# Output stages: the first router product inside the last projection, and three idle products behind it

### What does this kernel compute?

```python
x = layer_norm(ALPHA * x + mix @ w_o[l], ln_g[l, 0], ln_b[l, 0])   # output stage
# routed_moe(x, ...):
aff = jax.nn.sigmoid((xt @ router_w).astype(jnp.float32))          # 16 logits a token
sel = aff + router_b                                               # best group, then two experts of it
...
y = y + gates[:, e:e + 1] * (h @ w_down[e])                        # for each expert
```

### Which lines change?

The router product of tile 0 is issued in the middle of the last tile's projection, behind the fourth of its eight steps. A product of 128x256 with the identity, into a bank that nobody reads then, stands behind each of the router products of tiles 1 and 2 and behind the turn of tile 3.

```diff
+            def keep_awake(stage):
+                if stage in ("even_out", "odd_out"):
+                    nc.tensor.matmul(banks[5][:, 0:256], ident, x[:, 0, 0:256], start=True, stop=True)
...
                 if n == NT - 1:
-                    route_tile(stage, n - 3)
                     turn_tile(stage, n - 1)
                     route_tile(stage, n - 2)
+                    keep_awake(stage)
                     route_tile(stage, n - 1)
+                    keep_awake(stage)
                     turn_tile(stage, n)
+                    keep_awake(stage)
                     route_tile(stage, n)
...
-                        product(banks[k][:, :], [(lhs[:, t, n * P:(n + 1) * P], w_[:, t, :]) for t in range(KD)])\
-                            .then_inc(out_mm, 1)
+                        for t in range(KD):
+                            mm = nc.tensor.matmul(banks[k][:, :], lhs[:, t, n * P:(n + 1) * P], w_[:, t, :],
+                                                  start=(t == 0), stop=(t == KD - 1))
+                            if half_ == 1 and n == NT - 1 and t == KD // 2 - 1:
+                                route_tile(name, 0)
+                        mm.then_inc(out_mm, 1)
```

### What does the profiler show before the change?

How to read it: one execution, slowest core, us unless ns; L and a number is a source line. 1 busy time by engine, 2 the same in 40 slices (tenths; PEclk the granted TensorE clock), 3 DMA queues, 4 the chain that set the end, 5 groups by cost and what they waited for, 6 DMA issues and landing times.

```text
span 1891.2 us, 24448 instructions
## 1 busy us (share of the span) xinstructions
PE 1838.3 (97%) x10178; PEld 963.7 (51%) x10178; DVE 814.6 (43%) x1830; ACT 439.8 (23%) x937; POOL 94.0 (5%) x119
## 2 busy tenths in 40 slices
PE   8999999999999999999999999999999999999997
PEld 5444478888744446445546333334635546333332
DVE  5756364456578433125535100005687645100005
ACT  4223012232200013125501111113247501111112
POOL 0001000000000000000000200001011000200001
PEclk9999999999999999999998999999999997999999
DMA  4103522222344342200145899996112144899994
GB/s 176 67 23 120 225 76 72 76 89 89 118 174 175 127 177 89 89 1 14 54 172 196 334 425 416 412 400 240 45 45 101 46 167 172 322 423 417 413 404 175
DMA packets 75711, 347.83 MB, mean 184 GB/s; under 512 B 7064, under 2 KB 18344, under 8 KB 63184
## 3 DMA queue, kind: packets, MB, share of 16 engines
q1 hardware_dynamic: 61344, 296.69, 40.4%
q0 software_dynamic: 11232, 38.30, 5.4%
q10 hardware_dynamic: 3024, 11.25, 1.5%
HBM read 322.60 MB, written 23.09 MB: 183 GB/s over the span
## 4 chain that ended last, share of the span: by engine, by line
PE 92%; DVE 4%; ACT 2%; issue 1%; DMA 0%; ACTq 0%; DVEq 0%
PE psum L1440 26%; PE psum L745 22%; PE psum L1048 14%; PE psum L1139 7%; PE psum L993 4%; PE psum L1308 3%; PE psum L1349 2%; PE psum L1324 2%; PE psum L1251 2%; PE psum L1287 1%; PE psum L1422 1%; PE psum L1535 1%; PE psum L757 1%; PE psum L1466 1%; PE psum L1595 1%
## 5 line engine op out<-in xcount | busy, mean ns | idle before, releaser
L1440 PE MATMUL psum<-ring,scratch 128*32 128x512 f32 x3840 | 503.7, 593 | 3.0 <-DVE scratch L2850 1.6
L1440 PEld LDWEIGHTS psum<-ring,scratch 128*32 128x32 f32 x3840 | 140.2, 110 | 281.0 <-issue 272.8
L745 PE MATMUL psum<-ring,xT 128*128 128x512 f32 (+2 forms) x448 | 168.2, 533 | 0.7 <-PE psum L745 0.5
L745 PE MATMUL psum<-xT,ring 128*128 128x256 f32 (+1 forms) x496 | 160.9, 484 | 2.9 <-ACT xT L1713 1.8
L1048 PE MATMUL psum<-xT,ring 128*128 128x256 f32 x704 | 156.7, 380 | 3.3 <-PE psum L1048 2.7
L2848 DVE TENSOR_TENSOR scratch<-psum,scratch 128x512 f32<-128x512 f32 x24 | 16.6, 691 | 305.0 <-PE psum L1440 305.0
L1048 PEld LDWEIGHTS psum<-xT,ring 128*128 128x128 f32 x704 | 132.7, 190 | 25.4 <-issue 7.2
L745 PEld LDWEIGHTS psum<-xT,ring 128*128 128x128 f32 x496 | 93.3, 190 | 67.5 <-issue 60.4
L1440 PE MATMUL psum<-xT,scratch 128*32 128x512 f32 x768 | 127.0, 593 | 0.0
L745 PEld LDWEIGHTS psum<-ring,xT 128*128 128x128 f32 x448 | 79.7, 190 | 85.8 <-issue 77.6
L1048 PE MATMUL psum<-ring 128*128 128x256 f32 x528 | 117.6, 379 | 1.8 <-issue 1.8
(11 more groups left out here) (431 smaller groups left out, 2135.5 us busy)
## 6 DMA issues: line engine op xcount, KB each, us to landing
ring<-in_moe_w_gate SPq DMA_DIRECT2D x28, 2048.0 KB, 10.6
ring<-in_moe_w_up SPq DMA_DIRECT2D x28, 2048.0 KB, 13.3
ring<-in_moe_w_down SPq DMA_DIRECT2D x24, 2048.0 KB, 12.1
ring<-in_w_up SPq DMA_DIRECT2D x11, 2048.0 KB, 7.7
ring<-in_w_down SPq DMA_DIRECT2D x20, 1024.0 KB, 6.5
xT<-in_moe_w_down SPq DMA_DIRECT2D x8, 2048.0 KB, 11.1
expert_rows<-scratch ACTq DMA_DIRECT2D x20, 512.0 KB, 11.0
ring<-in_even_w_in SPq DMA_DIRECT2D x4, 2048.0 KB, 7.8
```

The source lines that it names most:

```text
L745: mm = nc.tensor.matmul(out_, lhsT, rhs, start=(j == 0), stop=(j == len(pairs) - 1))
L1440: mm = nc.tensor.matmul(bank[r, :], lhsT[:, t, r], w_[:, t, c0:c0 + 512], start=(t == 0), stop=(t == nk - 1))
```

### How long did it take before?

| | before |
|---|---|
| time, median of 3 (lowest to highest) | 1888.76 us (1887.88 to 1890.32) |
| profiled execution: time, span | 1892.87 us, 1891.2 us |
| TensorE busy | 1838.3 us, 97% |
| VectorE busy | 814.6 us, 43% |
| ScalarE busy | 439.8 us, 23% |
| mean granted clock of TensorE | 0.987 |
| chain that ended last | PE 92%, DVE 4%, ACT 2% |

### What did the forecast say?

It took the output stages' chain through projection, VectorE statistics, ScalarE root and copies, and TensorE router products as binding: 1.9 + 1.4 - 1.0 = 2.3 us a stage, 4.6 for two, giving 1893.3 us, 8 in 10 between 1888.5 and 1898.

### What happened to the run time?

The edit hardly moved the run time (+0.39%).

The changed kernel took 1897.4 us (median of 6, 1896.14 to 1899.4) against 1890.26 us (6 runs, 1887.88 to 1892.18) of the kernel before beside it: 7.1 us more, ratio 1.0039, 95% interval 1.003 to 1.0049. A second set gave 1898.27 us against 1890.23 us, 1.0044 (1.0031 to 1.0057). The profiled execution of after took 1897.78 us (span 1896.2 us), a middling one. That of before took 1892.87 us (span 1891.2 us), above all six of its kernel's runs. So the two traces differ by 4.9 us, and the rest has to come from the other executions.

What follows compares the result with a forecast made beforehand.

Steps and rivals of the forecast that it cites:

- the price of the move: Last projection of each output stage: the first tile's product inside it delays its end and everything behind by 1.86 us.
- the new idle time: TensorE behind the last projection, amid the small products: 1.6 us more idle time, with no cost of its own.
- at about the same distance from the projection's end: TensorE's clock amid the small products: expected to fall all the same, as far behind the projection as before.
- The idle products, as sized: Output stages: 0.47 us each at full clock, about 0.9 at half; two on the path, adding 1 to 1.9 us a stage.
- given back: Last tile's router product: idle products and turn may raise the clock for it, worth 1 to 1.7 us a stage.
- The other side: Output stages: clock holds throughout, VectorE's choices bind; odd stage gains 1.0 us, even loses 0.4; 1888.2 us; no separate chance.

Runs made afterwards that it cites:

- The runs with wide products in the gap: Against the move alone: the three idle products issued in TensorE's wait ahead of the second tile's router product; 1892.74 us, ratio 1.0009 to the kernel before.
- The gap alone: Against the move alone: only the first of the moved router product's eight steps kept inside the projection, seven left out; 1890.99 us, ratio 1.0 to the kernel before.
- the filled gap: Against the move alone: an unread second copy of the first tile's router product where it stood before; 1893.85 us, ratio 1.0022 to the kernel before.

### Why was the prediction right, and where it missed?

**The direction and the range held, the size did not quite.** Forecast were 4.6 us more than before (1893.3 us, 1888.5 to 1898.0); measured were 7.1 us, 1897.4 us against 1890.26. Of the 4.1 us between the two times, 1.5 are the kernel before, which the forecast took at 1888.76 us. The range held by 0.6 us, and the second set's 1898.27 us lies just above it.

**The main cause: a product was moved out of a wait and into the path.** Behind the last projection TensorE waits for VectorE's statistics and ScalarE's copies, and the first tile's router product had stood in that wait. Inside the projection it makes it 1.78 us longer in each stage (8.85 against 7.07 us), while tile 1's product still starts 3.84 us behind the projection's end. That is 3.6 us by the traces, half of the 7.1, forecast as 1.86 a stage. With a second copy of the product put into the projection and nothing else changed, the kernel took 1893.89 us against 1890.76; with the move and a copy in the old place, 1893.85 against 1890.91. So 2.9 to 3.1 us are shown for the length alone.

**The step that failed: the price of the move, with the new idle time at nothing.** The prediction priced the move by the longer projection alone, 3.7 us for both stages. By itself, without the idle products, it took 1897.45 and 1897.42 us in two sets, 6.7 and 7.2 us more than the kernel before. The prediction saw 1.6 us of idle time (it was 1.79) and let the clock fall "at about the same distance from the projection's end", at no price. In the traces it did, or later: 5.0 and 5.9 us behind the projection in the changed kernel (even and odd stage), 7.1 and 6.0 in its second trace, 5.9 and 4.3 before. But these are single executions. With a copy of the product in the wait where it had stood, so that TensorE did not idle there, the kernel was 3.6 us faster than with the move alone. All ten executions of the move alone had a mean granted clock of 0.986 to 0.988 and took 1895.93 to 1897.76 us. The two kernels with the lengthened projection and no gap behind it had 24 executions, spread from 0.986 to 0.991: the eleven at 0.990 or more took 1891.4 to 1895.4 us, the eight at 0.987 or less 1897.1 to 1900.7. So the open gap did not lengthen the executions at the low clock; it left none at the higher one.

The Trainium skill, "TensorE: Matmul & The Clock Gate", Part 1, says that "the default state is throttled, and activity releases the throttle". The runs with wide products in the gap agree with it: there the clock fell 7.5 and 8.6 us behind the projection, with the move alone at 4.4 to 6.0.

**What stays open.** The gap alone, with the projection within 0.22 us of its old length, took 1890.99 us against 1890.91: nothing that shows. So the second half of the move's loss needs both, the longer projection and the gap behind it. Whether the narrow products in the projection matter, or only that all behind them comes 1.6 us later, no run separates. Why the two together keep the clock down is not shown either, and the traces speak with two voices. Against the filled gap, the move alone lost 2.4 and 1.4 us (even and odd stage) between the projection's end and the ranks in one trace, 3.0 and nothing in the other. Against the lengthened projection alone, which has no gap, it lost nothing there (21.68 and 22.25 us in its first trace, 21.67 and 22.29 in that one). No trace here catches the moment in a favourable execution of the kernel before.

**The idle products, as sized, were a wash.** Forecast were 1.4 us a stage, less 1.0 given back. By themselves, with the first product left in place, they cost 2.3 us for both stages (1893.09 us), so more than the net 0.8; on top of the move, 0.4 us by one pair of sets (7.1 against 6.7 us above the kernel before) and 0.85 us side by side. The parts do not add up: counted the other way round, the move on top of the idle products cost 4.8 us, so the shares of the 7.1 us depend on the order. In the odd stage they gave back what was foreseen: the last tile's product ran in 1.96 us instead of 3.60, and the ranks came 1.06 us sooner behind the projection, with one idle product (0.82 us) on the path. In the even stage the clock did not come back in time: the last product took 3.59 us, two idle products stood on the path with 1.04 us each, and the ranks came 2.61 us later. At half clock one took 1.04 us on the path, where 0.9 was forecast. The same three in the gap ahead of the products, where TensorE waits anyway, brought the time from 1897.45 to 1892.74 us.

**The other side.** The case against was that the clock holds and VectorE binds, for a gain of 1.0 us in the odd stage, a loss of 0.4 in the even one, and 1888.2 us. No execution of the changed kernel came near it (the fastest took 1894.94 us). Its mechanism did show in one stage, with the idle products alone: the clock held until 13.0 us behind the projection, TensorE then waited 2.53 us for VectorE, and the ranks came only 1.5 us sooner (19.45 against 20.96 us behind the projection), of which 1.1 us was lost again before the first expert product.

### What carries over to other kernels?

Before a small product is moved "into the middle" of a larger one, look at what ended the wait in front of it: if the engine ran dry behind it, it was free where it was, and inside the work ahead of the wait it cost its full length here (1.78 us a stage). Work that is only to keep TensorE's clock up did best here in a wait of TensorE ahead of the narrow products, not between them: the same three products were at best a wash between them and worth 4.7 us in the gap. Even so, no arrangement was faster than the kernel before; the best one with the moved product in full was 2.0 us slower. Where the clock toggles, one trace of each kernel can show no difference in a stage (21.68 against 21.67 us) while the medians differ by 3.6 us, so the spread of the executions and their granted clocks are to be read beside the traces.

### What did the runs show of the hardware that was not expected?

- TensorE's clock fell while its records show it busy: 1.00 busy with the clock at 0.87 and then 0.50 (1571 to 1573 us of after), in products of 128x16, some 2 us behind a wait of 1.79 us. In the even stage of the kernel before there was no such wait: TensorE was busy for at least 0.95 of every microsecond from 992 us, and the clock fell at 997.0 us.
- A short idle time by itself cost nothing here: 1.79 us of it behind a projection with a single narrow step in its middle left the time at 1890.99 against 1890.91 us. Behind one with all eight narrow steps in its middle the open gap went with 3.6 us more than the filled one.
- The granted clock moves the time elsewhere too. Around 150 us, long before the change acts, it dips in nine of the ten traces; from 148 to 160 us it was 0.72 in the first trace of the move alone and 1.00 in that of the lengthened projection alone, which ended its even projection 2.9 us sooner (990.37 against 993.26 us) by the same instructions. So part of the spread between executions arises where the change does nothing. The two stretches, in this order (PE, PEld, DVE, ACT, POOL busy with counts, granted clock, DMA share, GB/s):

```profile
148.00:160.00 12.00, 11.19 (x41) 7.45 (x42) 11.50 (x27) 1.96 (x3) 0.00 (x0) 0.72 0.00 0
```

```profile
148.00:160.00 12.00, 10.82 (x48) 6.85 (x49) 11.52 (x27) 2.20 (x3) 0.00 (x0) 1.00 0.00 0
```
